# Attention stage: the durations in the table from which the instruction order is made are set to those of the trace

**Profiler page.** One profiled execution on the slowest core, in us unless ns is written; L12 is line 12 of the kernel. 1 busy time (PEld: TensorE's weight loads), 2 busy tenths in 40 slices (PEclk: granted clock), 3 DMA queues, 4 the chain that ended last, 5 costly groups with the idle time before them and its releaser, 6 DMA issues. The chain is left out here.

```text
span 2415.9 us, 60872 instructions; the slowest of 8 cores (2412.1 to 2415.9 us)
## 1 busy us (share of the span) xinstructions
PE 2352.6 (97%) x20984; PEld 1742.1 (72%) x20984; DVE 1382.7 (57%) x3109; ACT 1323.8 (55%) x3151; POOL 371.7 (15%) x539
## 2 busy tenths in 40 slices
PE   6999999999999899999999999999999999999998
PEld 4778777778878666766667666777777777777776
DVE  2445445445444566676766665666666655555565
ACT  3445445445444777777777774444444444444444
POOL 1112112111111222222323231000000000000000
PEclk9999999999999999999999999999999999999999
DMA  9955655736428423223222227511111111111110
GB/s 183 173 113 92 108 114 90 111 93 103 93 74 207 124 69 104 86 89 98 63 87 66 81 72 243 168 45 45 45 45 50 49 45 45 45 45 45 44 45 36
DMA packets 189851, 213.38 MB, mean 88 GB/s; under 512 B 113968, under 2 KB 159152, under 8 KB 185552
## 3 DMA queue, kind: packets, MB, share of 16 engines
q1 hardware_dynamic: 185872, 171.63, 24.9%
q0 software_dynamic: 3680, 37.87, 12.4%
HBM read 182.28 MB, written 82.35 MB: 110 GB/s over the span
## 5 line engine op out<-in xcount | busy, mean ns | idle before, releaser
L1568 ACT ACTIVATE s_pe<-psf 128x512 bf16<-128x512 f32 x824 | 442.4, 601 | 123.8 <-PE psf L1474 81.7
L1929 PE MATMUL psf<-s_wdn,s_uT 128*128 128x512 bf16 x1408 | 306.5, 379 | 0.0
L1951 ACT COPY psf<-s_halo 128x2 f32<-128x2 f32 x308 | 50.2, 163 | 376.0 <-PE psf L1917 373.2
L1929 PEld LDWEIGHTS psf<-s_wdn,s_uT 128*128 128x128 bf16 x1408 | 137.7, 98 | 162.7
L1998 DVE SCALAR_TENSOR_TENSOR s_t<-psf,s_cw,s_t 128x256 f32<-128x256 f32 x352 | 169.5, 481 | 88.0 <-ACT s_t L1954 85.0
L1961 ACT ACTIVATE s_ge<-s_t,s_cb 128x256 f32<-128x256 f32 x352 | 178.7, 508 | 54.1 <-DVE s_t L1999 53.1
L1999 DVE SCALAR_TENSOR_TENSOR s_t<-psf,s_cw,s_t 128x256 f32<-128x256 f32 x352 | 170.3, 484 | 37.8 <-DVE s_t L1998 1.4
L1954 ACT ACTIVATE s_t<-psf,s_cw 128x256 f32<-128x256 f32 x352 | 169.1, 480 | 0.5
L1489 PEld LDWEIGHTS bank<-s_VS,s_pe 128*128 128x128 bf16 x2176 | 123.2, 97 | 60.3 <-issue 4.7
L1722 POOL TENSOR_TENSOR s_ONS<-s_ONS,s_ft 128x256 f32<-128x256 f32 x128 | 97.3, 760 | 383.6 <-DVE s_ft L1675 383.6
L2006 DVE TENSOR_TENSOR s_uT<-s_ge,psf 128x256 bf16<-128x256 f32 x352 | 144.7, 411 | 7.6 <-ACT s_ge L1961 7.1
(11 more groups left out here) (297 smaller groups left out, 4886.6 us busy)
## 6 DMA issues: line engine op xcount, KB each, us to landing
s_xt<-x SPq DMA_DIRECT2D x32, 512.0 KB, 3.4
x_scr<-s_xt SPq DMA_DIRECT2D x32, 512.0 KB, 4.0
wup_scr<-w_up POOLq DMA_DIRECT2D x16, 704.0 KB, 13.9
s_X<-x SPq DMA_DIRECT2D x16, 512.0 KB, 21.4
s_late<-x SPq DMA_DIRECT2D x16, 512.0 KB, 21.2
ma_scr<-s_maT SPq DMA_DIRECT2D x16, 512.0 KB, 15.7
s_maTN<-ma_scr SPq DMA_DIRECT2D x32, 256.0 KB, 4.5
s_WO<-x_scr SPq DMA_DIRECT2D x16, 512.0 KB, 6.5
```

Source lines behind the costliest of these rows:

```text
L1568: eng.activation(out=pe_[(p - 1) % 7][:], in_=scb[(p - 1) % 3][:, :], func=AF.Exp, scale=0.125).then_inc(s_exp, 1)
L1929: ins = eng.matmul(pd[:, :], lhsT=uT[:, fc, sub * 128:(sub + 1) * 128], rhs=wdn[:, fc, half * 512:(half + 1) * 512], start=(fc == 0), stop ...
```

**Timings so far.**

- time before, median of 3: 2417.82 us (2416.05 to 2427.24)
- the profiled execution's own time: 2417.4 us
- its span on the slowest core: 2415.9 us (cores: 2412.1 to 2415.9)
- TensorE matmul busy: 2352.6 us, 97% of the span
- VectorE busy: 1382.7 us, 57%
- ScalarE busy: 1323.8 us, 55%
- GpSimd busy: 371.7 us, 15%

**Reference program.**

```
s      = qh . kcmp * scale - slopes * dcmp           # 127 compressed keys
p_cmp  = softmax(where(cmask, s, NEG)) * cmask
o_cmp  = p_cmp @ vcmp
imp    = (p_cmp @ overlap) summed over heads, forced and future blocks set
sel    = top_k(imp, 8)                               # blocks of 64 keys
o_sel  = softmax(q . k[sel] ...) @ v[sel]            # selected blocks
o_win  = softmax(q . k[last 512] ...) @ v[last 512]  # sliding window
o      = gt[0]*o_cmp + gt[1]*o_sel + gt[2]*o_win
y_B    = o @ W_nsa_o
x      = x + (sigmoid(g_A)*y_A + sigmoid(g_B)*y_B) @ W_out
...
x      = x + conv_ffn(rmsnorm(x)) ;  out = rmsnorm(x)
```

**Change tried.** Eleven of the durations in `b_order`, all of items of VectorE, ScalarE or GpSimd, get new values. The lists of items, the rules by which one is picked, the durations of TensorE's items and the instructions themselves stay as they are. So the same instructions are issued, in an order that may be another on each engine.

```diff
@@ pair, product
-                others.append((("B",) + p, "DVE", 0.333, [("X",) + p]))
+                others.append((("B",) + p, "DVE", 0.40, [("X",) + p]))
-                others = [(("D",) + acc, "DVE", 0.95, [("C",) + p] + more),
-                          (("S",) + acc, "POOL", 0.77, [("D",) + acc, ("c_o", n, sub)])]
+                others = [(("D",) + acc, "DVE", 1.08, [("C",) + p] + more),
+                          (("S",) + acc, "POOL", 0.74, [("D",) + acc, ("c_o", n, sub)])]
-                    others.append((("nso", n, sub), "POOL", 0.57, [("S",) + acc] + ([("otr", n - 1, sub, 0)] if n else [])))
+                    others.append((("nso", n, sub), "POOL", 0.66, [("S",) + acc] + ([("otr", n - 1, sub, 0)] if n else [])))
@@ prologue
-                q += group(("q", n, rr), 2, 0.874, old_a, "ACT" if ev[0] == "qea" else "DVE", ev, 1.2 if ev[0] == "qea" else 1.41)
+                q += group(("q", n, rr), 2, 0.874, old_a, "ACT" if ev[0] == "qea" else "DVE", ev, 1.04 if ev[0] == "qea" else 1.3)
-                               [(("c_mask",) + k, "DVE", 0.6, [("c_exp",) + k + (0,), ("c_exp",) + k + (1,)])] if g else [])
-                s += group(("c_pi",) + k, 1, 0.22, [("c_mask",) + k], "DVE", ("c_imp",) + k, 0.9)
-                s += group(("c_po",) + k, 1, 0.234, [("c_mask",) + k], "DVE", ("c_o",) + k, 0.94,
-                           [] if self.easy(n, sub) else [(("c_top",) + k, "DVE", 1.61, [("c_imp",) + k, ("c_o",) + k])], after=[("nso", n - 2, sub)] if n >= 2 else [])
+                               [(("c_mask",) + k, "DVE", 0.69, [("c_exp",) + k + (0,), ("c_exp",) + k + (1,)])] if g else [])
+                s += group(("c_pi",) + k, 1, 0.22, [("c_mask",) + k], "DVE", ("c_imp",) + k, 0.93)
+                s += group(("c_po",) + k, 1, 0.234, [("c_mask",) + k], "DVE", ("c_o",) + k, 1.02,
+                           [] if self.easy(n, sub) else [(("c_top",) + k, "DVE", 1.87, [("c_imp",) + k, ("c_o",) + k])], after=[("nso", n - 2, sub)] if n >= 2 else [])
@@ epilogue
-                           [(("merge", n, cc), "POOL", 1.11, [("noev", n, cc)])])
+                           [(("merge", n, cc), "POOL", 1.2, [("noev", n, cc)])])
```

**Predicted.** The prediction took TensorE to bound the attention stage. From 2417.8 us it took 4 us of waits and added 1.5 us brought back, about 2415 us; it predicted 2415.5 us, range 2409 to 2421 us.

**After the run.** The edit hardly moved the run time (-0.38%).

The kernel after takes 2408.34 us (median of 21 executions; before 2417.05 us in as many). The ratio of after to before is 0.9962, with a 95% interval of 0.9954 to 0.9970: a gain of 9.2 us (0.0038 of 2417), faster but by less than 0.5%. Both medians hold some executions in which one die ran at a lower clock; the ratio leaves them out. In the profiled executions the cores span 2399.2 to 2405.7 us, before 2412.1 to 2415.9 us, so the slowest core is 10.2 us shorter.

The account below looks back on a forecast made before the run.

Parts of the forecast that it names:

- about 4 us of waits gone: Attention stage: a third of some 12 us of TensorE waits ending on items with too short a duration would go.
- 1 to 2 us brought back: Attention stage: a new order shifts every later choice and brings back 1 to 2 us of waits elsewhere.
- TensorE bounds the stage: Attention stage, 820 to 1480 us: TensorE is busy 55.2 to 59.4 us of each 60 us stretch, 640.4 of 660 us.
- the waits for VectorE's other items: Attention stage: of about 21 us of listed waits, only some 12 us, on items with too short durations, were counted.
- the feared wait: Epilogue transposes or projections landing beside GpSimd's cast or merge, each worth a wait like 2.2 us; four would make 2424 us.
- The claim that no order changes the tail much: Last stretch of the attention stage, 4.8 us idle: nothing is left to fill with, so no such order changes it much.
- the 19.6 us of idle time: Attention stage, 820 to 1480 us: only about 19.6 us of idle TensorE can be won by any order of the same instructions.

Follow-up runs that it names:

- the longer hand-over: Against the kernel before, only the planned delay from a VectorE item's end to TensorE seeing it goes from 0.3 to 0.4 us; 2415.71 us, ratio 0.9998.

**Why the time fell by four times what was forecast.**

The forecast was a gain of 2.3 us, to 2415.5 us: about 4 us of waits gone, less 1 to 2 us brought back. Measured are 9.2 us.

**The main cause.** The plan from which the instruction order is made underrated how long VectorE's queue is, so TensorE's list placed products, transposes and projections before VectorE had delivered. With the longer durations TensorE's listed waits for VectorE in the main part of the attention stage (820 to 1450 us) fall from 11.1 to 3.9 us, and its idle time there from 15.5 to 8.4 us. That it is VectorE's durations is shown by a kernel with only VectorE's six longer numbers: ratio 0.9962, the same as the whole change (0.9962). That the direction matters, and not a new order as such, is shown by a kernel with all eleven numbers moved by the same amounts the other way: 1.0041, and 20.8 us of waits for VectorE.

**What was right.** TensorE bounds the stage, the direction was faster, and the size was under 0.5%. The waits on which the forecast rested also behaved as it said. It held that some 12 us of TensorE's waits end on an item whose number was too short, and that a third of them, about 4 us, would go. Over the whole stage they fall from 12.1 to 8.2 us (medians of the eight cores), by 3.9 us.

**The step that failed: the waits for VectorE's other items were put at nothing.** The forecast counted a wait as curable only when the item that ended it had a number that was too short. Over the whole stage, waits that ended on items of VectorE whose numbers were left alone fall from 6.8 to 2.1 us, by 4.7 us, more than those that were counted. Of the kernel before, core 1, 820 to 1450 us:

```profile
PE psf L1489 <- DVE s_pe L1663: 3.4, 9, 0.8
PE psf L1446 <- DVE s_QT L1641: 1.8, 3, 0.7
PE psf L1514 <- DVE s_xt L1698: 1.4, 1, 1.4
PE psf L1446 <- DVE s_QX L1641: 1.4, 2, 0.8
```

Of the kernel after, core 1, the same stretch:

```profile
PE psf L1489 <- DVE s_pe L1663: 0.9, 4, 0.4
PE psf L1446 <- DVE s_QT L1641: 0.6, 1, 0.6
PE psf L1446 <- DVE s_QX L1641: 0.6, 1, 0.6
```

Line 1641 writes the selection rows and line 1698 adds to the residual; neither duration was changed. Their waits, 3.2 and 1.4 us, are 1.2 us and none after. These items share VectorE's queue with masks and row ends, and the selection rows also follow from a choice of blocks whose number was corrected, so the plan now expects them later too; no run separates the two ways. Conversely, with the mask's number corrected alone the masks' waits hardly moved (3.8 to 3.5 us in the main part), with all but the mask's they fell to 3.2 us, and with both they fell to 1.4 us.

**The term for what the new order would bring back, 1 to 2 us, was too large.** The waits for ScalarE rose by 0.7 us, from 1.1 to 1.8 in the main part. Listed waits for GpSimd there, which the forecast feared, are 1.0 us before and 0.6 us after. In the tail, the last part of the stage from 1450 us, the feared wait did come, but only in part: on core 0, the slowest after, the last output projection stands 1.9 us behind GpSimd's merge (0.8 us before), on the other cores 0 to 1.2 us.

```profile
1471.34 7.07 PE L1514 MATMUL psf<-s_WO,s_maTN 128*128 128x512 bf16 x32 [1.87 <-POOL s_maTN L1740]
```

**The claim that no order changes the tail much was wrong.** Before, every core shows a granted clock of 0.83 to 0.85 of full in the ten microseconds from 1470 us, that is some 3 us at the lower of its two levels (1.2 GHz instead of 2.4); after, four of the eight cores stay at full clock from 1450 us to the feed-forward. TensorE in the tail, of core 1 before and of core 0 after:

```profile
1471.49 0.38 PE L1497 MATMUL psf<-s_ident,s_nso 128*128 128x128 bf16 x4 [2.18 <-POOL s_nso L1734]
1472.82 2.90 PE L1506 MATMUL psf<-s_noT,s_AR 128*128 128x256 bf16 x16 [0.94 <-DVE s_noT L1682]
1475.52 4.37 PE L1425 MATMUL psf<-s_X,s_WG 128*128 128x256 bf16 x32
```

```profile
1460.99 0.38 PE L1497 MATMUL psf<-s_ident,s_nso 128*128 128x128 bf16 x4 [1.51 <-POOL s_nso L1734]
1462.32 1.91 PE L1506 MATMUL psf<-s_noT,s_AR 128*128 128x256 bf16 x16 [0.95 <-DVE s_noT L1682]
1464.06 3.66 PE L1425 MATMUL psf<-s_X,s_WG 128*128 128x256 bf16 x32
```

The same 16 and 32 matmuls take 7.27 us before and 5.57 us after, 1.7 us less. The row ahead of them has a stop of 2.18 us in one and of 1.51 us in the other. The length of the stops alone does not decide the clock: after, the four cores that fell to the lower level and the four that did not all have stops of 1.51 to 1.53 and 0.94 to 0.95 us. What decides it stays open. On the four cores with the lower clock after, this part gained nothing, so over all cores it is worth about 0.8 us.

**The sum.** As means of the eight cores, which add up, the stage is 10.5 us shorter (703.7 to 693.2). TensorE's idle time falls by 8.1 us (26.1 to 17.9), the lower clock, at the start and in the tail, costs 0.7 us less (6.0 to 5.3), and the rest of its busy time falls by 1.7 us (671.6 to 669.9). The idle time agrees with the listed waits: 3.9 and 4.7 us gone and 0.7 us new. The rest of the busy time is no faster matmul, as the instructions are the same; a part of it may be time lost at stops that the trace shows as busy (last section). The measured time fell by 9.2 us, with 7.3 to 11.1 us as its interval, which holds the 10.5.

**Why no duration is the true one.** In the main part VectorE's mask has a median of 418 ns, a mean of 476 and a longest of 1380. Of the kernel before, core 1, 820 to 1450 us (shortest/median/longest ns):

```profile
L1663 DVE TENSOR_TENSOR s_pe<-s_pe,s_caus x122: 404/418/1380, 824.8 to 1449.6; 128x512 bf16<-128x512 bf16 x122
```

A single number can only be a compromise over that spread. Moving all numbers twice as far left 0.4 us of waits for VectorE and brought 2.6 us of waits for ScalarE (1.1 before, 3.7); by the traces the stage was another 2.6 us shorter (690.6 us against 693.2), by the times the two can't be told apart (0.9947 against 0.9962, intervals overlapping). So nothing shows the corrected numbers to be the best ones, and a margin of that size did no harm here. How far one can go is open.

**What to carry to other kernels.**

Where an order is planned from durations, a number that is too short for a crowded engine makes the plan too early for everything behind it in that engine's queue, so price the correction by all waits for that engine, not by the waits on the corrected items alone. If the engine that bounds has other ready work, try the long side: numbers twice as far up cost 2.6 us in waits for ScalarE and no measurable time here, numbers moved the other way by the amounts of the change cost 9.9 us. And judge such a change by the idle time of the bounding engine in that stage on every core, which shows differences of 2 us that the time alone can't resolve.

**What the runs showed of the hardware.**

**Some of VectorE's instructions are longer beside a GpSimd addition.** The kernel before, core 1 (start us, length us, engine; rows of other instructions left out):

```profile
908.24 0.17 DVE L1672 RECIPROCAL s_rdd<-bank 128x4 f32<-128x4 f32 x1
908.47 0.72 POOL L1722 TENSOR_TENSOR s_ONS<-s_ONS,s_ft 128x256 f32<-128x256 f32 x1 [1.25 <-DVE s_ft L1675]
908.52 0.70 DVE L1673 TENSOR_TENSOR s_rdd<-s_rdd,s_SG 128x4 f32<-128x4 f32 x1
...
909.73 1.29 DVE L1663 TENSOR_TENSOR s_pe<-s_pe,s_caus 128x512 bf16<-128x512 bf16 x2
910.02 0.72 POOL L1722 TENSOR_TENSOR s_ONS<-s_ONS,s_ft 128x256 f32<-128x256 f32 x1 [0.82 <-DVE s_ft L1675]
...
911.31 0.41 PE L1489 MATMUL bank<-s_VS,s_pe 128*128 128x65 bf16 x8 [0.46 <-DVE s_pe L1663]
```

The multiply of 4 elements at 908.52 takes 0.70 us and ends 0.03 us after GpSimd's addition; the median of this line is 0.16 us. The two masks at 909.73 take 1.29 us together, where two of median length take 0.84, and again the addition ends within them; TensorE stops for 0.46 us behind them. Instructions of VectorE that read one operand from SBUF or none keep their length from 820 to 1450 us: the reciprocals of line 1672 take 160 to 185 ns, the additions of line 1698 664 to 690 ns. The Trainium skill, "SBUF — State Buffer", section "SBUF: two separate sides", says that VectorE with two SBUF inputs and a GpSimd instruction that reads SBUF take one port pair in turn, the later one blocked for the whole instruction of the first. The trace agrees with that, with 0.70 us against 0.16. No kernel here took GpSimd's additions away, so this is read from the traces and not tested.

**A stop of TensorE can be longer than its row says.** The kernel before, core 1:

```profile
906.96 0.28 PE L1489 MATMUL bank<-s_VS,s_pe 128*128 128x65 bf16 x4
...
907.07 0.38 PE L1474 MATMUL psf<-s_QX,s_KV 128*128 128x512 bf16 x1
...
910.57 0.28 PE L1489 MATMUL psf<-s_VW,s_pe 128*128 128x65 bf16 x4
```

Four products of 65 columns are shown as 0.28 us, but the next matmul starts 0.11 us after their start. The products at 910.57 are followed by the stop above, and the next start comes at 911.31, 0.74 us later: 0.63 us were lost and 0.46 us are listed. So this stop hides 0.17 us in the busy time. As an estimate from this one stop, 13 listed stops fewer (33 to 20) make 2.2 us, where the busy time without the lower clock fell by 1.7 us (672.5 to 670.8, medians). The count of stops is not the whole account: with the longer hand-over it is 10 lower than before, and that busy time is 0.5 us higher (673.0). The Trainium skill, "Perfetto Trace Analysis", section "Tensor Engine Instruction (MATMUL, LD_WEIGHTS)", says that TensorE's ends are estimated and not observed; the overlap of these rows agrees. For the forecast it means that the 19.6 us of idle time on one core were not the whole of what could be won.
